# Value transposes and key norms of stick-breaking pairs share slots with other attention products; gated heads' value products stand next to the following head

**Profile.** How to read it: one execution, slowest core, us unless ns; L and a number is a source line. 1 busy time by engine, 2 the same in 40 slices (tenths; PEclk the granted TensorE clock), 3 DMA queues, 4 the chain that set the end, 5 groups by cost and what they waited for, 6 DMA issues and landing times.

```text
span 2710.0 us, 38394 instructions
## 1 busy us (share of the span) xinstructions
PE 2610.4 (96%) x12250; PEld 2059.1 (76%) x12250; DVE 1657.0 (61%) x2625; ACT 746.8 (28%) x1391; POOL 453.5 (17%) x454
## 2 busy tenths in 40 slices
PE   8999899999899989999899989999999999999999
PEld 5776688887667668888766658888888887788887
DVE  6755666454775566645567776644458888564452
ACT  3333232120333332212145541100025555210000
POOL 4111112112111111121201101211111110111111
PEclk9999999999899999999999989999999999999999
DMA  3221233333122123333311113333332221233333
GB/s 110 55 63 54 77 88 100 93 101 101 48 55 63 55 70 101 94 99 94 92 47 55 54 32 94 100 93 101 93 93 63 63 62 47 78 93 100 94 100 94
DMA packets 417270, 214.80 MB, mean 79 GB/s; under 512 B 6819, under 2 KB 416014, under 8 KB 417166
## 3 DMA queue, kind: packets, MB, share of 16 engines
q1 hardware_dynamic: 416144, 212.89, 27.3%
q10 hardware_dynamic: 1022, 0.58, 0.1%
HBM read 211.34 MB, written 2.10 MB: 79 GB/s over the span
## 4 chain that ended last, share of the span: by engine, by line
PE 81%; DVE 10%; ACT 4%; issue 4%; POOL 1%; DVEq 0%; ACTq 0%; POOLq 0%
PE acc L633 69%; PE sc L740 2%; PE sc L1046 1%; DVE scratch L1438 1%; PE tp L633 1%; DVE w_lo L1168 1%; PE tp L763 1%; PE po L786 1%; PE po L633 1%; PE aux L646 1%; DVE scratch L1432 1%; ACT scratch L1914 1%; DVE xT L1357 1%; ACT scratch L1912 0%; PE tp L902 0%
## 5 line engine op out<-in xcount | busy, mean ns | idle before, releaser
L633 PE MATMUL acc<-h_hi,w_hi 128*128 128x512 f32 x1968 | 814.1, 414 | 31.0 <-DVE h_lo L1146 24.2
L576 POOL TENSOR_SCALAR w_hi<-w_raw 128x1024 fp32r<-128x1024 f32 x390 | 415.1, 1065 | 2211.6 <-PE acc L633 2134.3
L633 PE MATMUL acc<-h_hi,w_lo 128*128 128x512 f32 x1968 | 776.0, 394 | 0.0
L633 PE MATMUL acc<-h_lo,w_hi 128*128 128x512 f32 x1968 | 774.7, 394 | 0.0
L1168 DVE TENSOR_TENSOR w_lo<-w_raw,w_hi 128x1024 fp32r<-128x1024 f32 x390 | 477.4, 1224 | 75.6 <-POOL w_hi L576 75.5
L633 PEld LDWEIGHTS acc<-h_hi,w_hi 128*128 128x128 f32 x1968 | 373.2, 190 | 147.3 <-issue 46.4
L633 PE MATMUL acc<-mid_hi,w_hi 128*128 128x512 f32 x1120 | 440.4, 393 | 7.3 <-DVE mid_lo L1699 3.2
L633 PE MATMUL acc<-mid_lo,w_hi 128*128 128x512 f32 x1120 | 439.8, 393 | 0.0
L633 PE MATMUL acc<-mid_hi,w_lo 128*128 128x512 f32 x1120 | 438.6, 392 | 0.0
L633 PEld LDWEIGHTS acc<-h_hi,w_lo 128*128 128x128 f32 x1968 | 372.9, 190 | 81.4 <-issue 1.4
L633 PEld LDWEIGHTS acc<-h_lo,w_hi 128*128 128x128 f32 x1968 | 373.8, 190 | 80.0 <-issue 10.9
(11 more groups left out here) (316 smaller groups left out, 2672.9 us busy)
## 6 DMA issues: line engine op xcount, KB each, us to landing
w_raw<-in_mlp_w_dram SPq DMA_DIRECT2D x128, 512.0 KB, 4.1
w_raw<-in_w_in_dram SPq DMA_DIRECT2D x48, 512.0 KB, 3.9
w_raw<-in_w_gate_dram SPq DMA_DIRECT2D x44, 512.0 KB, 3.8
w_raw<-in_w_up_dram SPq DMA_DIRECT2D x44, 512.0 KB, 3.8
w_raw<-in_w_down_dram SPq DMA_DIRECT2D x32, 512.0 KB, 4.2
w_raw<-in_hg_w_in_dram SPq DMA_DIRECT2D x32, 512.0 KB, 4.1
w_raw<-in_sb_w_qkv_dram SPq DMA_DIRECT2D x24, 512.0 KB, 3.8
w_raw<-in_w_out_dram SPq DMA_DIRECT2D x16, 512.0 KB, 4.1
```

The costliest lines, as they stand in the source:

```text
L576: nc.gpsimd.tensor_scalar(to, w_raw[:, slot], 1.0, 1.0, ALU.mult, ALU.mult).then_inc(w_rounded, 1)
L633: mm = pe.matmul(bank[:], w[:, k], r[:, k], start=(k == 0 and i == 0), stop=(k == k_tiles - 1 and i == 2))
```

**Timings so far.**

| | before |
|---|---|
| time, median of three | 2715.2 us |
| the profiled execution: its own time / its span | 2711.78 us / 2710.0 us |
| TensorE busy, whole span | 2610.4 us (96%) |
| VectorE / ScalarE / GpSimd busy | 61% / 28% / 17% |
| stretch 1380 to 1610 us (stick-breaking): TensorE / VectorE busy | 214.63 / 176.78 of 230 us |
| stretch 2020 to 2310 us (gated heads): TensorE / VectorE busy | 279.77 / 235.38 of 290 us |
| mean granted TensorE clock | 0.984 |

**Task.**

```python
def stick_breaking_mixer(h, w_qkv, q_gain, k_gain, w_o):     # 16 heads of 64
    q, k, v = split(h @ w_qkv, 3)
    q, k = rmsnorm(q, q_gain), rmsnorm(k, k_gain)            # per head
    z = q @ k.T / 8                                          # blocks of 128 queries, s < t
    log_between = reverse_cumsum(log_stay) - log_stay        # log_stay = log_sigmoid(-z)
    o = exp(log_sigmoid(z) + log_between) @ v
    return o @ w_o

def hgrn2_mixer(h, w_in, lower_bound, norm_gain, w_o):       # 8 heads of 128
    q, f, i, g = split(h @ w_in, 4)
    # forget = lb + (1 - lb) * sigmoid(f); k = 1 - forget; the value is i
    # S_t = diag(f_t) S_{t-1} + k_t v_t^T ; o_t = S_t^T q_t
    o = rmsnorm(o, norm_gain) * sigmoid(g)
    return o @ w_o
```

**Patch.** In the stick-breaking stage the four value transposes go from slot 4 to slot 2, behind the weight products and transposes that stand there, and the sum of squares of the keys goes from slot 10 to slot 9, behind the scores of that slot. In the gated stage the four value transposes go from slot 1 to slot 0, right behind the diagonal scores; and where a following head exists, slot 15's share of the stream now comes ahead of the head's value products, so that these are followed directly by the next head's diagonal scores.

```diff
@@ -911,14 +911,14 @@
                         weighted(p if t >= 2 else p - 1, (par if t >= 2 else par - 1) % 2, behind, not previous)
                     if current and k % 3 == 2 and (previous or t >= 1):
                         transposed(p if t >= 1 else p - 1, (t + 3) % NB)
-                    if current and k == 4:
+                    if current and k == 2:
                         pe.wait_ge(aux_free, aux_n)
                         u = 3 * par + 2
                         pe.wait_ge(evacuated[u % 2], U_SB // 2 + 3 * pp + u // 2 + 1)
                         for j in range(NB):
                             mm = pe.transpose(aux[:, j * P:j * P + P], vraw[:, j * P:j * P + P], ident[:])
                         mm.then_inc(aux_done, 1)
-                    for i, at in ((0, 6), (1, 10)):
+                    for i, at in ((0, 6), (1, 9)):
                         if following and k == at:
                             pe.wait_ge(aux_free, aux_n + 1 + i)
                             pe.wait_ge(raw_square, 2 * p + 2 + i + 1)
@@ -1034,6 +1034,11 @@
                             c = slice(b * P, b * P + P)
                             mm = pe.matmul(sc[1][:, c], hk[par % 2][:, c], hq[par % 2][:, c], start=True, stop=True)
                         mm.then_inc(level_scored, 1)
+                        pe.wait_ge(evacuated[0], half + 2)
+                        pe.wait_ge(aux_free, a_hgv(i, first))
+                        for j in range(NB):
+                            mm = pe.transpose(aux[:, j * P:j * P + P], hvraw[:, j * P:j * P + P], ident[:])
+                        mm.then_inc(aux_done, 1)
                     if current and 3 <= k < 3 + len(HALVES):
                         lv = k - 3
                         h = HALVES[lv]
@@ -1056,6 +1061,8 @@
                         pe.matmul(tp[0][:, 2 * P:S], hx256[:, 0:P], hx256[:, 2 * P:S], start=True, stop=True)
                         pe.matmul(tp[1][:, 0:2 * P], hx256[:, P:2 * P], hx256[:, 2 * P:S], start=True,
                                   stop=True).then_inc(cross_scored, 1)
+                    if following:
+                        share(work, k, HG_SLOTS)
                     if current and k == 15:
                         pe.wait_ge(aux_free, a_hgv(i, first) + 1)
                         pe.wait_ge(level_taken, 8 * i + 8)
@@ -1069,15 +1076,10 @@
                             mm = pe.matmul(po[:, c * P:c * P + n], hvtok[:, b], hoff[:, at:at + n], start=False,
                                            stop=True, skip_group_check=True)
                         mm.then_inc(hg_pv_done, 1)
-                    share(work, k, HG_SLOTS if following else HG_SLOTS + TAIL)
+                    if not following:
+                        share(work, k, HG_SLOTS + TAIL)
                     if par == -1 and k == 3:
                         sum_squares(block2_norm(2)[2], A_HG)
-                    if current and k == 1:
-                        pe.wait_ge(evacuated[0], half + 2)
-                        pe.wait_ge(aux_free, a_hgv(i, first))
-                        for j in range(NB):
-                            mm = pe.transpose(aux[:, j * P:j * P + P], hvraw[:, j * P:j * P + P], ident[:])
-                        mm.then_inc(aux_done, 1)
                     if current and previous and k == 2:
                         hg_norm(i - 1)
```

**Predicted.** The prediction took TensorE to bound both stages. With stick-breaking at no change and about 1.3 us saved in seven gated heads, it forecast 2713.9 us, between 2709.5 and 2717.

**After the run.** Change in run time: -0.26%.

The changed kernel takes 2705.93 us (median of 8 runs, 2702.73 to 2710.39) against 2714.68 us (median of 8, 2712.03 to 2715.80): a ratio of 0.9974, 95% interval 0.9965 to 0.9983. One execution of the kernel before, of the 31 measured beside the first four experiments, took 4335.26 us at a mean granted clock of 0.555, and the ratios leave it out. The profiled execution took 2704.35 us, its span is 2702.6 us, 7.4 us shorter than before.

What follows compares the result with a forecast made beforehand.

Steps and rivals of the forecast that it cites:

- joining: On TensorE, both stages: fewer changes between stream and attention products, none removed; about 1.3 us less for the whole.
- the stick-breaking stage at no change: Stick-breaking stage: transposes fill perhaps 0.1 us a pair, the keys' sum may cost 0.1 to 0.2; no change in all.
- stick-breaking transposes only fill a wait of 0.1 us: Stick-breaking pairs: transposes in slot 2 fill part of the wait ahead of slot 3's scores, perhaps 0.1 us, seven pairs.
- the keys' sum of squares finds its input in slot 9, and may cost back 0.1 to 0.2 us a pair: Stick-breaking pairs, slot 9: input should be ready; the weight load is hidden less, perhaps 0.1 to 0.2 us a pair.
- 0.18 us a head is saved on the way back to the stream: Gated heads, behind the value products: first stream product's extra 0.18 us saved in seven of eight heads, about 1.3 us.
- the only wait of the stretch that comes back is that of the cross products: Gated stretch, TensorE busy 279.77 of 290 us: the recurring wait, cross products for VectorE, sums to only 3.1 us.
- value transposes in a gated head bring little: Gated heads: four more transposes in a row cost 0.12 us each, about the 0.45 us the four cost alone.
- the earlier copy clears ScalarE's way: Gated heads, ScalarE: the value copy, now earlier, clears its way; given as a reason why slower is unlikely, no size.
- The way to slower: Gated heads: ScalarE's output work 1.4 us later, TensorE stands about 1 us a head; 8 us, 2723 us; slower: chance 0.06.

Runs made afterwards that it cites:

- the first four experiments: Each against the kernel before: pairs' value transposes to slot 2 alone, 0.9994; GpSimd's rounding later, 0.9992; slot 15's order alone, 0.9996; ScalarE's cross-score copy earlier, 0.9999.
- four of the experiments: Against the kernel before: slot 15's order alone, 2712.64 us; cross-score copy earlier, 2712.57; that copy plus later rounding, 2710.38; both gated-head edits, 2709.36.

**Why the prediction was wrong.**

The prediction expected a gain from joining alone: attention products of TensorE stand next to each other, so it changes less often between them and the stream of projection products. It put the stick-breaking stage at no change, gave 0.18 us to each of seven gated heads (1.3 us), and called the whole 2713.9 us with 82% for no change. The change measured 2705.93 us against 2714.68, a ratio of 0.9974 (0.9965 to 0.9983).

**The main cause.** The change is faster mainly since it takes away two waits that have nothing to do with joining. In the stick-breaking pairs a scan on VectorE collided with a rounding on GpSimd; in the gated heads the value products waited for ScalarE's copy of the cross scores. With TensorE's program left as it was, the rounding made later and the copy made earlier, five steady pairs fell from 145.38 to 143.82 us, six steady heads from 212.47 to 210.87 and the first head from 35.34 to 34.62: 3.9 us, where the change itself gets 5.3 us in these stretches (143.67, 210.35 and 33.83). The other 1.4 us comes nearly all from the value transposes of the gated heads, moved one slot up: against a kernel with slot 15's order alone changed (the stream's share ahead of the value products) they bring 0.9 us in the first head and 0.5 us in the six steady ones. The end of the stick-breaking stage brings 1.8 us, in part with a higher granted clock, and how that splits wasn't settled. These are 7.1 of the 7.4 us between the two profiled executions.

**That stick-breaking transposes only fill a wait of 0.1 us: the missed term.** The prediction weighed the four transposes by their own time, rightly (0.12 us each, 0.45 us alone), and stopped at TensorE. Even the wait was not there to fill in a steady pair: the scores of slot 3 start 6.78 us into the pair before and 7.21 us after, later by all that the transposes take (1447.97 - 1441.19, 1448.09 - 1440.88). It didn't ask what their place does to the end of the stream unit, and what that end sets off. It sets off GpSimd's rounding of a weight tile, and in the kernel before this began 0.16 us ahead of a VectorE scan: 1.19 us instead of 0.40, in six pairs. After, the rounding begins 0.27 us behind the scan's start. The rounding made later by itself, with no product moved, brings 1.55 of the 1.71 us that five pairs gain.

The Trainium skill, page "SBUF — State Buffer", section "Who interferes with whom", states that a VectorE instruction with two SBUF inputs contends with a GpSimd instruction that reads SBUF, and that whichever comes first has the shared ports for its whole length. By that rule the trace agrees on the scan: it has two such inputs, is held until the rounding is over when it starts 0.16 us behind it (it ends 0.27 us after the rounding, where it takes 0.40 us by itself), and takes its usual 0.40 us when it starts 0.27 us ahead of it. The other half of the rule hardly shows here: a rounding that began 0.18 us into a scan of 0.42 us lasted 1.08 us, where one clear of the scans, in the kernel with the rounding made later, lasted 1.05.

**That the keys' sum of squares finds its input in slot 9, and may cost back 0.1 to 0.2 us a pair.** It did find it. No cost was seen: with the transposes moved alone five pairs took 143.71 us, with the sum moved as well 143.67.

**That 0.18 us a head is saved on the way back to the stream: the wrong step in the heads.** The row read for it is right, but it is one end of the move only. The return from value products to the stream is gone, and the way from value products to the next head's scores takes 1.31 us where the way to the stream took 1.13. With the stream's share put ahead of the value products and nothing else changed, six heads took 210.77 us; with the order kept and the copy made early, 210.87. Joining is worth 0.10 us in six heads, not 1.1. The 1.6 us (0.27 us a head) came from a wait the prediction missed: value products that started 0.40 us behind the product ahead, where 0.23 is the pace, held by ScalarE's copy that ended 0.10 us before. That is 0.17 us; the rest goes within the first group of these products, 0.88 us instead of 0.97 once they no longer wait. The prediction said that the only wait of the stretch that comes back is that of the cross products; the list of waits counts from modelled ends and leaves this one out. The distance between two starts shows it.

**That value transposes in a gated head bring little.** Added to the new order of slot 15, they bring 0.09 us in a steady head, about right. In head 0 they bring 0.9 us: ScalarE's copy of the values, ahead of the first exponential in its queue, comes sooner, and the first level products start 0.23 us behind the product ahead instead of 1.00. The prediction used this very fact, that the earlier copy clears ScalarE's way, against its slower case, and gave it no price.

**The way to slower**, ScalarE's output work pushed into the next head and its first level products late, didn't come: the first level products start 0.23 us behind the product ahead in the changed kernel.

**The clock had no term.** From pair 7 to head 0 the changed kernel is 1.8 us shorter, with a granted clock of 0.88 instead of 0.80 over the 43.4 us behind pair 7, which is some 7 us less at 1.2 GHz. Two of the kernels with only the heads' part touched also ran at 0.88 there and were 0.9 us shorter in this stretch; a third, at 0.84, was no shorter, nor were the two with the rounding made later, at 0.80 to 0.81. So perhaps half of the 1.8 us goes with the clock; the full 1.8 us appears only where the transposes moved (444.31 us with them moved alone). In the last pair the wait ahead of slot 3's scores fell from 0.88 to 0.45 us with them, but how this half splits further was not tried. In the last head it went the other way for four of the experiments: 28.4 us at about 7 us of 1.2 GHz, 30.94 at about 17, 32.75 at about 24. The changed kernel's profiled execution had the 28.4, as the kernel before had, so the last head is no part of its gain. A kernel that took both waits away still took 2710.38 us, with the last head 2.5 us longer than before. Why the clock falls for 24 us in one of these kernels and 7 in another, whose work there is the same, stays open. Nor does one profile say whether it belongs to the kernel or to the execution: 30 executions of the kernel before ran at mean granted clocks from 0.981 to 0.988 over the whole and took 2708.96 to 2715.74 us, the shorter ones mostly at the higher clocks. The medians over these executions and over all those of the others point the way of the profiles: 0.983 for the kernel before, 0.9845 for the changed one (0.983 to 0.986), 0.9815 and 0.982 for slot 15's order alone and the early copy alone.

**What to carry to other kernels.**

When products move on the bottleneck engine, follow what their new end sets off on the other engines: a rounding that starts 0.4 us earlier or later decides whether it holds a scan until it is over. Read short waits from the distance between starts, against the pace of the stream, and not from the list of waits; and price a saved return together with the new way in. A gain of 2 us (six heads here) can be given back by 4 us of a lower clock where a stage runs out, so compare stage by stage, with the granted clock of each.

**What the runs showed of the hardware.**

- A VectorE scan of 128x128 float32 that takes 0.40 us by itself took 1.19 us when it started 0.16 us into a GpSimd rounding of 128x1024 float32 that lasts 1.05 to 1.08 us; it ended 0.27 us after it. One that started 0.27 us ahead of such a rounding took 0.40 us.
- The same trace shows it elsewhere. A VectorE product of two 128x512 float32 tiles in SBUF took 0.69 us outside a rounding and 1.02 us (median of 40) when it began inside one; the same shape with one input in PSUM took 0.69 us either way.
- Neighbouring float32 products are no cheaper than a return to the stream: 1.31 us from the second group of value products to the diagonal scores, 1.13 us from the same group to the stream, and 0.41 us instead of 0.23 for the stream's first product.
- The same 120 or so products of the last head took 28.4, 30.9 or 32.7 us at a mean granted clock of 0.88, 0.72 or 0.64, each in one profiled execution of a kernel.
